# An encoder layer on eight cores: plain f32 products, two-bank keys and values, and a reordered first stage

**Profile.** One profiled execution on the slowest core, in us unless ns is written; L12 is line 12 of the kernel. 1 busy time (PEld: TensorE's weight loads), 2 busy tenths in 40 slices (PEclk: granted clock), 3 DMA queues, 4 the chain that ended last, 5 costly groups with the idle time before them and its releaser, 6 DMA issues.

```text
span 559.8 us, 9673 instructions; the slowest of 8 cores (546.1 to 559.8 us)
## 1 busy us (share of the span) xinstructions
PE 505.0 (90%) x3852; PEld 493.7 (88%) x3852; DVE 329.9 (59%) x628; ACT 302.4 (54%) x501; POOL 320.9 (57%) x151
## 2 busy tenths in 40 slices
PE   2697888998988999998798879999999999999994
PEld 2597788998988999998697769899999999999993
DVE  3979789889376695226767753565555555500025
ACT  5585684763565522126677335476666666643343
POOL 0563569887234343233631446678888888888850
PEclk9797768888888899999789979999999999999997
DMA  8989972006521412202423424446666555556622
GB/s 249 293 191 270 277 264 77 0 1 180 193 76 59 130 39 76 76 2 65 114 66 129 151 76 151 150 148 192 181 186 186 185 177 181 188 159 193 203 85 75
DMA packets 23948, 79.69 MB, mean 142 GB/s; under 512 B 2880, under 2 KB 6368, under 8 KB 23520
## 3 DMA queue, kind: packets, MB, share of 16 engines
q1 hardware_dynamic: 23904, 79.09, 46.1%
HBM read 78.03 MB, written 1.05 MB: 141 GB/s over the span
## 4 chain that ended last, share of the span: by engine, by line
PE 63%; DVE 13%; ACT 7%; DMA 7%; issue 5%; POOL 3%; SPq 0%; DVEq 0%; ACTq 0%
PE psum L1199 44%; PE psum L1492 11%; DMA w_raw<-in_weights 4%; PE psum L1255 4%; ACT w L935 2%; POOL w L471 2%; DMA st<-in_x_all 2%; DVE mixf L835 1%; PE psum L1257 1%; ACT comb L947 1%; DVE rt L607 1%; PE psum L1383 1%; DVE hc L829 1%; DVE prob L766 1%; DVE comb L550 1%
## 5 line engine op out<-in xcount | busy, mean ns | idle before, releaser
L471 POOL TENSOR_TENSOR w<-w_raw,w 128x1024 fp32r<-128x1024 f32 x112 | 269.5, 2412 | 194.4 <-ACT w L935 194.1
L935 ACT ACTIVATE w<-w_raw 128x1024 fp32r<-128x1024 f32 x114 | 120.3, 1056 | 103.6 <-PE psum L1199 46.7
L1199 PE MATMUL psum<-hc,w 128*128 128x258 f32 (+1 forms) x864 | 125.8, 311 | 23.0 <-DVE hc L538 10.7
L1199 PEld LDWEIGHTS psum<-hc,w 128*128 128x128 f32 x864 | 121.3, 219 | 25.3 <-issue 10.7
L1199 PE MATMUL psum<-h,w 128*128 128x258 f32 x1056 | 128.5, 284 | 1.0 <-POOL w L471 1.0
L1199 PEld LDWEIGHTS psum<-h,w 128*128 128x128 f32 x1056 | 128.1, 189 | 1.2 <-POOL w L471 1.2
L1492 PE MATMUL psum<-hid,w 128*128 128x256 f32 x528 | 62.9, 280 | 0.8 <-DVE w L514 0.7
L1492 PEld LDWEIGHTS psum<-hid,w 128*128 128x128 f32 x528 | 62.4, 188 | 1.2 <-DVE w L514 0.9
L1199 PE MATMUL psum<-ho,w 128*128 128x272 f32 (+1 forms) x384 | 48.7, 287 | 0.0
L858 DVE TENSOR_TENSOR upf<-psum,rstd 128x258 f32<-128x258 f32 x44 | 18.7, 426 | 49.7 <-PE psum L1199 49.6
L1199 PEld LDWEIGHTS psum<-ho,w 128*128 128x128 f32 x384 | 47.4, 196 | 0.5 <-issue 0.5
(11 more groups left out here) (171 smaller groups left out, 670.2 us busy)
## 6 DMA issues: line engine op xcount, KB each, us to landing
w_raw<-in_weights SPq DMA_DIRECT2D x114, 512.0 KB, 4.5
st<-in_x_all SPq DMA_DIRECT2D x16, 512.0 KB, 10.3
bias<-in_bias SPq DMA_DIRECT2D x16, 220.0 KB, 2.8
comb<-in_x_outer SPq DMA_DIRECT2D x1, 1920.0 KB, 12.0
tab_raw<-in_tab SPq DMA_DIRECT2D x1, 1040.0 KB, 10.1
gates<-in_x_own SPq DMA_DIRECT2D x2, 516.0 KB, 8.2
x<-in_x_own SPq DMA_DIRECT2D x1, 1032.0 KB, 5.5
out_y<-y SPq DMA_DIRECT2D x4, 256.0 KB, 2.3
```

What stands on the lines that cost most here:

```text
L471: G.tensor_tensor(place(s, 1)[..., cols], source(s)[..., cols], f32(place(s, 0))[..., cols], ALU.subtract).then_inc(w_tail, 1)
L935: nc.scalar.activation(place(s, 0), source(s), ACT.Copy).then_inc(w_head, 1)
L1199: last = mm(dst, left(x, k), right(z, k), start=start and n == 0 and (x, z) == SPLIT[0], stop=stop and n == len(ks) - 1 and (x, z) == SPLI ...
```

**Timings so far.**

- time, median of 3 executions: 561.43 us (557.8 to 562.6)
- the profiled execution: 561.88 us, its slowest core's span 559.8 us
- spans of the 8 cores: 546.1 to 559.8 us
- busy, PE / DVE / ACT / POOL: 505.0 / 329.9 / 302.4 / 320.9 us
- the chain that ended last: PE 63%, DVE 13%, ACT 7%, DMA 7%, issue 5%, POOL 3%

**Task.**

```python
def hybrid_layer(x, norm1_g, w_in, b_gate, rpb, w_fa, w_nb, w_out, norm2_g, w_up, conv_w, conv_b, w_down):
    h = rms_norm(x, norm1_g)
    u_f, q, k, v, g = jnp.split(h @ w_in, [o1, o2, o3, o4], axis=-1)
    g = jax.nn.sigmoid(g.reshape(b, s, N_BRANCHES, D_MODEL) + b_gate)
    # fourier_mix: jnp.fft.fft2(ug, axes=(1, 3), norm="ortho").real, 4 groups of 128 channels
    a_branch = fourier_mix(u_f) @ w_fa
    # 8 heads of 64; each query sees 8 rows x 16 columns around it, softmax with a relative bias
    n_branch = neighbourhood_attention(q, k, v, rpb) @ w_nb
    x = x + (g[:, :, 0] * a_branch + g[:, :, 1] * n_branch) @ w_out
    up = depthwise_conv_seq(rms_norm(x, norm2_g) @ w_up, conv_w, conv_b)
    val, gate = jnp.split(up, 2, axis=-1)
    return x + (jax.nn.silu(gate) * val) @ w_down      # a final rms_norm follows
```

**Modification.** Five things are changed.

1. The DFT over positions takes `comb` and its table as plain f32, in one product of 130 columns instead of those two, without heads and tails; four PSUM banks of one tile each replace the pairs of banks, and the sum by VectorE after each tile goes.
2. v and the probabilities stay plain f32, and their product is one f32 product instead of three; the copies out of PSUM alternate between ScalarE and VectorE.
3. For v and k the 480 outer tokens form one product in one bank and the 256 own ones another, own first; VectorE takes the results out in 10 (v) and 3 (k) cuts instead of 7 and 2.
4. The `conv`, `edge`, `mask` and bias loads no longer wait for the DFT's last results.
5. In the first stage ScalarE makes all squares of the tokens, the core's own norm is summed by 8 f32 products of TensorE instead of by VectorE and one product, the token norms pass through PSUM, and the loads, squares, roots and scalings of the tokens stand earlier among the weight units.

```diff
...
-COUNTS = (("gate", 16), ("q", 3), ("dft", 16), ("q_last", 1), ("u", 4), ("fa", 4), ("v", 4), ("k", 4), ("nb", 4), ("out", 8),
...
-        DVE_SQUARES = 2
...
-        TOKENS_AFTER = {1: (0, 1), 2: (2, 3), 3: (4,), 4: (5,), 5: (6,), 6: (7,), 8: (8,), 9: (9, 10), 10: (11,), 12: (12, 13),
-                        13: (14, 15)}
-        TABLES_AFTER = 15
-        SQUARES_AFTER = {0: (3,), 1: (4,), 2: (5,), 3: (6, 7), 6: (8, 9), 7: (10, 11), 10: (12,), 11: (13, 14), 12: (15,)}
...
+                        11: (15,)}
+        TABLES_AFTER = 14
+        SQUARES_AFTER = {0: (3,), 1: (4, 5), 2: (6,), 3: (7,), 4: (8,), 5: (9, 10), 6: (11,), 7: (12,), 8: (13, 14), 9: (15,)}
+        ROOT_AFTER, SCALE_AFTER, SPLIT_AFTER = (0, 3, 6, 9), (1, 4, 7, 10), 14
...
+        def tile_norm(j):
+            return ps[:, 4, j * FOLD:(j + 1) * FOLD]
...
-            def tile_square(part):
-                dve.wait_ge(st_in[part], 16)
-                after(V.tensor_tensor_reduce(out=comb[:, NT - 1, part], in0=st[:, 0, part], in1=st[:, 0, part], scale=1.0,
-                                             scalar=0.0, op0=ALU.mult, op1=ALU.add,
-                                             accum_out=norm_small[:, 0, part:part + 1]))
-            tile_square(0)
-            dve.wait_ge(sq_done, 1)
-            V.tensor_reduce(tmp[:, 0], sq_c.rearrange("p k t -> p t k"), AX.X, ALU.add).then_inc(sumsq_in, 1)
-            tile_square(1)
             dve.wait_ge(sum_mm, 1)
             norm(N_OWN, ps[:, 7, 0:HALO], tmp[:, 1], tmp[:, 2], tmp[:, 3], rstd_c[:, :])
             after(V.tensor_copy(rstd_w[:, LEFT:LEFT + OWN], rstd_c[:, 1:1 + OWN]))
...
             def norm_tile(i):
-                sumsq, mean, root, t, r = (norm_small[:, j] for j in range(5))
-                dve.wait_ge(sq_done, 1 + FOLD * (i + 1) - DVE_SQUARES)
-                norm(N_TILE + i, sumsq, mean, root, t, r)
+                sumsq, guess, root, t, r = (norm_small[:, j] for j in range(5))
+                mean, guess_ps, factor = (tile_norm(j) for j in range(3))
+                dve.wait_ge(sq_done, 1 + FOLD * (i + 1))
+                if i:
+                    dve.wait_ge(combined, 4 * (i - 1) + 2)
+                V.tensor_scalar(mean, sumsq, 1.0 / D, EPS, ALU.mult, ALU.add).then_inc(mean_done, 1)
+                dve.wait_ge(root_done, N_TILE + i + 1)
+                V.reciprocal(guess, root)
+                after(V.reciprocal(guess_ps, root))
+                after(V.tensor_tensor(t, guess, guess_ps, ALU.mult))
+                after(V.tensor_tensor(t, t, mean, ALU.mult))
+                after(V.tensor_scalar(factor, t, -0.5, 1.5, ALU.mult, ALU.add))
+                after(V.tensor_tensor(r, guess, factor, ALU.mult))
                 ready(tile_rstd)
...
             def dft_tail(d):
                 m, cs = divmod(d, 2)
                 dve.wait_ge(at_head, d + 1)
-                V.scalar_tensor_tensor(at[:, 1, cs, m], dft_sum[:, d % 2], g1[:, m:m + 1], f32(at[:, 0, cs, m]), ALU.mult,
-                                       ALU.subtract).then_inc(at_tail, 1)
-            for s in range(FIRST["dft"], FIRST["dft"] + RING):
-                w_tails(s)
-            for d in range(DFT_UNITS):
-                dve.wait_ge(unit_done, FIRST["dft"] + d + 1)
-                if d >= 2:
-                    dve.wait_ge(at_tail, d - 1)
-                V.tensor_reduce(in_order(dft_sum[:, d % 2]), dft_out(d), AX.X, ALU.add).then_inc(dft_done, 1)
-                if d:
-                    dft_tail(d - 1)
-                if d + RING < DFT_UNITS:
-                    w_tails(FIRST["dft"] + d + RING)
+                V.scalar_tensor_tensor(in_order(at[:, 1, cs, m]), dft_out(d), g1[:, m:m + 1], in_order(f32(at[:, 0, cs, m])),
+                                       ALU.mult, ALU.subtract).then_inc(at_tail, 1)
+            for d in range(DFT_TILES):
+                dft_tail(d)
...
             for m in range(HEADS // 2):
                 dve.wait_ge(unit_done, FIRST["v"] + m + 1)
-                low, high = (ps[:, b] for b in kv_banks(m))
...
                 cuts = []
                 for h in range(HALVES):
                     keys = dst[:, h * KEYS:(h + 1) * KEYS].rearrange("p (r c) -> p r c", c=KC)
                     cols = slice(KEY_COL0[h], KEY_COL0[h] + KC)
-                    top = ROW_WIN // 2
+                    top, bottom = ROW_WIN // 2, ROW_WIN // 2 + OWN_ROWS
                     scale = window_rows(rstd_w)[:, :, cols]
-                    cuts.append((keys[:, 0:top], low[:, COL_WIN:LEFT].rearrange("p (r c) -> p r c", c=GRID_W)[:, :, cols],
-                                 scale[:, 0:top]))
-                    cuts.append((keys[:, top:], high[:, 0:(KEY_ROWS - top) * GRID_W].rearrange(
-                        "p (r c) -> p r c", c=GRID_W)[:, :, cols], scale[:, top:]))
+                    for rows, src in ((slice(top, bottom), own[:, 0:OWN]), (slice(0, top), outer[:, COL_WIN:LEFT]),
...
                 for j in range(3):
-                    i = 3 * m + j
-                    dve.wait_ge(v_head, i + 1)
-                    dst, src = v_place(m, j, 1), v_turn(m, j)
-                    V.tensor_tensor(dst, src, f32(v_place(m, j, 0)), ALU.subtract).then_inc(v_tail, 1)
+                    if not v_by_act(m, j):
+                        dve.wait_ge(v_turned, 3 * m + j + 1)
+                        V.tensor_copy(v_place(m, j), v_turn(m, j)).then_inc(v_dve, 1)
...
-            def p_tail(n):
-                dve.wait_ge(pT_head, n + 1)
+            def p_copy(n):
                 t, r = divmod(n, 2)
-                V.tensor_tensor(pT[0:CHUNK, t % 2, 1, :, r], turned(n), f32(pT[0:CHUNK, t % 2, 0, :, r]),
-                                ALU.subtract).then_inc(pT_tail, 1)
+                dve.wait_ge(p_turned, n + 1)
+                if t >= 2:
+                    dve.wait_ge(o_mm, t - 1)
+                V.tensor_copy(pT[0:CHUNK, t % 2, :, r], turned(n)).then_inc(pT_dve, 1)
...
             head(2)
-            tile_square(2)
-            square_root(N_OWN, tmp[:, 2], tmp[:, 1])
...
                 if m == 0:
-                    pe.wait_ge(sumsq_in, 1)
-                    column_sum(7, tmp[:, 0], HALO)
+                    pe.wait_ge(sq_done, 1)
+                    for k in range(KD):
+                        ins = mm(ps[:, 7, 0:HALO], ones[:, :], sq_c[:, k], start=k == 0, stop=k == KD - 1)
+                    ins.then_inc(sum_mm, 1)
...
                 query(m)
-            pe.wait_ge(tab_tail, 2)
-            pe.wait_ge(tab_tail_dve, 1)
+            pe.wait_ge(tab_in, 16)
             pe.wait_ge(mean_done, N_TILE + NT)
-            for d in range(DFT_UNITS):
-                cs = d % 2
-                left = unit(FIRST["dft"] + d)
-                if d >= 2:
-                    pe.wait_ge(dft_done, d - 1)
+            for d in range(DFT_TILES):
+                m, cs = divmod(d, 2)
+                if d < 2:
+                    pe.wait_ge(combined, 4 * NT - (0 if cs else 2))
+                if d >= 4:
+                    pe.wait_ge(at_tail, d - 3)
                 for r in range(2):
-                    dst = ps[:, 4 + 2 * (d % 2) + r]
                     for n in range(NT):
-                        last = n == NT - 1
-                        mm(dst[:, 0:2 * HALF_K], left(0, 2 * n + r), tab[:, n, 2 * cs + r].rearrange("p a k -> p (a k)"),
-                           start=n == 0, stop=last)
-                        ins = mm(dst[:, 0:HALF_K], left(1, 2 * n + r), tab[:, n, 2 * cs + r, 0], start=False, stop=last,
+                        ins = mm(ps[:, 4 + d % 4, r * HALF_K:(r + 1) * HALF_K], comb[:, n, 2 * cs + r, m * P:(m + 1) * P],
+                                 position_table(tab)[:, n, 2 * cs + r], start=n == 0, stop=n == NT - 1,
...
             for kind in ("v", "k"):
                 for m in range(HEADS // 2):
                     left = unit(FIRST[kind] + m)
-                    low, high = kv_banks(m)
-                    if m < 2 and kind == "v":
+                    outer, own = kv_banks(m)
+                    if m == 1 and kind == "v":
+                        pe.wait_ge(mean_done, N_OUTER + 1)
+                    elif m and kind == "v":
+                        pe.wait_ge(v_f, V_CUTS * (m - 1))
+                    elif kind == "k":
+                        pe.wait_ge(v_f, V_CUTS * min(m + 3, 4))
+                        if m >= 2:
+                            pe.wait_ge(k_f, K_CUTS * (m - 1))
+                    three(ps[:, own, 0:OWN], left, lambda z, k: hc[:, z, k, 1:1 + OWN], range(KD))
+                    if m == 0 and kind == "v":
                         pe.wait_ge(xo_tail, KD)
-                        if m:
-                            pe.wait_ge(mean_done, N_OUTER + 1)
-                    elif kind == "v":
-                        pe.wait_ge(v_f, 7 * (m - 1))
-                    else:
-                        pe.wait_ge(v_f, 7 * min(m + 3, 4))
-                        if m >= 2:
```

(76 more changed lines are left out.)

168 lines of the change are left out of this document (76 added, 92 removed).

**Forecast.** TensorE was taken to set the order around the change. DFT wait and start -4, v and k -8.5, attention -1.5 and v's copies -1.5 us sum to -15.5 us, giving 546 us, range 536 to 556.

**After the run.** Run time went down by 2.8%.

| | before | changed |
|---|---|---|
| time, median of 4 executions each | 560.71 us | 543.28 us (541.59 to 547.09) |
| ratio, 95% interval | | 0.9715 (0.964 to 0.979) |
| spans of the 8 cores, profiled execution | 546.1 to 559.8 us | 527.7 to 541.8 us |
| once more, on one chip, 7 and 4 executions | 557.84 us | 542.81 us, ratio 0.9726 (0.9699 to 0.9754) |

The account below looks back on a forecast made before the run.

Parts of the forecast that it names:

- v and k: Products for v and k: 192 of 272 columns (26.6 us) and 192 of 208 (23.3) become 192 of 480 (41 us), -8.5 us.
- The DFT's products: Position DFT on TensorE: 128 pairs of products, 34.3 us, become 128 plain f32 products costing again about 34 us.
- The way into and out of the DFT: Before the DFT: no 1.8 us wait for the operands' split, and a start perhaps 2 us earlier still, -4 us.
- the 1.8 us of waiting for the split: Before the DFT's products: TensorE's 1.8 us wait for the split of its operands goes, part of the -4 us.
- The reordered first stage: First loads and squares: reordered, they let the DFT start perhaps 2 us earlier, since the token chain ends sooner.
- Attention and v's own copies: Attention: 96 split products become 32 of f32, shorter handover, -1.5 us; v's own copies, -1.5 us more.
- The way to the slower side: f32 products don't overlap weight loads: DFT 78 us, kernel about 590; milder form 568; slower by over 1%, chance 0.08.

**Why the prediction was right in its time and wrong in three of its steps.**

The time was forecast at 546 us and came out at 543.28, and the sum of -15.5 us at -17.4. The main cause of the gain is the Fourier transform over positions (DFT) in plain f32: put into the kernel before by itself (with its banks, and loads that no longer wait for it) it took 549.01 us against 559.08, 10 of the 17 us, 8 to 12 by the interval. That the sum of the forecast came within 3 us was luck: its steps erred by about as much in opposite directions. The transform gave 10 us that were not in it, its start came 8 us later than forecast, and v and k gave 3 us where 8.5 were forecast.

**The DFT's products: forecast 34 us before and after, so no gain; 6.8 us were gained.** The cost of an f32 product was right in kind: two instructions, each as long as one split product of twice the columns. Wrong was what had held the stretch before on most cores. The forecast took the slowest core's row, 31.23 of 33 us busy, for the stage's limit everywhere, and overlooked its clock, 0.81. The same 30 us of the kernel before on core 0, then on the slowest, core 3 (busy us of PE, PEld, DVE, ACT, POOL; clock):

```profile
97.00:127.00 30.00, 27.16 (x223) 26.12 (x222) 29.32 (x46) 20.04 (x28) 19.89 (x14) 1.00 0.00 1
```

```profile
97.00:127.00 30.00, 30.00 (x227) 30.00 (x226) 25.55 (x47) 20.38 (x28) 25.12 (x15) 0.81 0.00 1
```

On core 3, and on core 2 beside it, TensorE did hold the stretch, and for such a core the forecast was about right: the old DFT lasted 34.1 us on core 3 and 35.4 on core 2, and the plain one, where a core of the changed kernel with the old load order had 0.81, 34.0. But on core 0 the old DFT lasted 35.6 us at the higher clock, with TensorE pausing and VectorE busy 29.32 of 30 us. With half of TensorE's instructions there left out it still took 32.7 us on core 0, VectorE busy 31.30 of 32 and TensorE waiting 13.1. VectorE's three tasks for each of 16 tiles, its share of the split, the sum of the two halves and the tail of the result, set the pace of about 2.2 us a tile. The tail, whose tensors both lay in SBUF, took between 0.47 and 2.0 us there, while GpSimd split its half beside it. The change takes away the first two tasks and leaves a tail that reads PSUM, 0.487 us a tile; TensorE then runs its 256 instructions without a pause in 28.7 us.

**The way into and out of the DFT: forecast 4 us off its start; the start came 4.0 later, and the handover behind it 3.0 earlier.** With the DFT changed alone its start came at 90.8 us instead of 93.7, so the 1.8 us of waiting for the split, and a little more, were gained as forecast. The forecast missed the handover. VectorE, which set the pace, was still two tiles behind when TensorE had done its last product of the DFT, and its last three tails took 1.8, 1.8 and 2.6 us; on core 0 of the kernel before (start, length; idle before it and for what):

```profile
128.59 3.08 PE L1199 MATMUL psum<-hc,w 128*128 128x258 f32 x24
136.07 4.24 PE L1199 MATMUL psum<-at,w 128*128 128x258 f32 x18 [4.40 <-DVE at L626]
```

The last query unit covers 3.08 us of VectorE's lag and 4.40 are left. In each kernel with the plain DFT the gap is that unit's own 3.0 us (3.3 on a core at 0.81). So the main cause, VectorE's work per tile, gave 6.8 us in the stretch and 3.0 behind it.

**The reordered first stage: forecast about 2 us of gain; it costs 9 us by its order.** With the old order put back alone the changed kernel took 533.84 us instead of 542.81, on the same chip, and with the whole first stage put back 536.97. That holds where the clock stays up: in another run of the same kernel with the old order, on another chip, the transform began 10.8 us earlier than in the changed kernel too, but two to four cores fell to a mean clock near 0.92 in each execution, and the time was 543.22 us. The row that the forecast had no eye for is the wait of the queue that starts the loads. Core 0 of the changed kernel: the starts of SyncE's loads, in time (start, length, line), L404 the weights, L427 the tokens.

```profile
28.13 0.33 SPq L404 DMA_DIRECT2D w_raw<-in_weights  x1
38.28 0.33 SPq L427 DMA_DIRECT2D st<-in_x_all  x1
38.66 0.43 SPq L404 DMA_DIRECT2D w_raw<-in_weights  x1
...
42.92 0.63 SPq L404 DMA_DIRECT2D w_raw<-in_weights  x1
55.41 0.33 SPq L427 DMA_DIRECT2D st<-in_x_all  x1
55.78 0.43 SPq L404 DMA_DIRECT2D w_raw<-in_weights  x1
```

And TensorE on the same core (start, length; idle before it and for what):

```profile
50.45 7.92 PE L1168 MATMUL psum<-hc,w 128*128 128x258 f32 x48 [6.74 <-POOL w L468]
58.71 3.17 PE L1168 MATMUL psum<-hc,w 128*128 128x258 f32 x24 [0.34 <-POOL w L468]
66.53 8.26 PE L1168 MATMUL psum<-hc,w 128*128 128x258 f32 x48 [4.65 <-POOL w L468]
```

From 28.46 to 38.28 and from 43.55 to 55.41 us the queue starts nothing. A token load stands at its head and waits until VectorE has folded the tile whose buffer it takes; the loads of weights stand behind it, though their buffers are free or come free. TensorE runs dry at 43.7 us and again at 61.9 (the two long waits of the lines above). On all eight cores the queue waits 19.9 to 24.8 us at token loads in the changed kernel, and at most 0.3 with the old order, in which they stand further back. TensorE's waits for GpSimd's tails of the gate and query weights are 18.9 us on core 0 of the changed kernel and 10.0 with the old order. And the tokens needed no earlier start: with the old order too TensorE went from its query units into the DFT without a pause, so the tokens were ready in time.

The other half of the stage's part did gain something: with the old order, squares on ScalarE and the own norm by TensorE started the DFT at 87.1 us, and without them at 89.8; the times were 533.84 and 536.97 us, with intervals of the ratios that touch.

**v and k: forecast -8.5 us; about 3 came.** Fewer, wider products did save TensorE's time, but the term was sized wrong. A product of 480 columns took 216 ns from start to start, and 215 were forecast. The base was too dear: the 139 and 121 ns for 272 and 208 columns were busy time divided by the count, which holds the way of each group's last product through the array, and from a core whose clock was 0.96 in that stretch. From start to start the two take 125 and 112 ns at full clock (medians), so 192 of each save 4.0 us. Of these 1.1 go to a new wait of TensorE for VectorE, which has 13 cuts to make instead of 9, and 2.9 are left: core by core (median) the stretch takes 69.4 us in the kernel before and 66.6 in the changed one. The table makes it 4.3, as its medians mix cores of the kernel before at two clocks. With v and k put back alone the changed kernel took 546.27 us, 3 more. Fewer columns than 208 would save nothing more: a product of 16 columns takes 112 ns too. The Trainium skill, "TensorE: Matmul & The Clock Gate", section on LDWEIGHTS, prices a load at its columns over 1.2 GHz, 107 ns for 128; the 112 ns are within 5% of that estimate. That the weight load is this floor was not tried by itself.

**Attention and v's own copies: forecast -3 us; alone they gave 3.8.** TensorE lost what was forecast, 15.1 us for 13.3, and attention with its handovers still got 2.4 us shorter, the turn of v 1.3.

**The way to the slower side, f32 products that don't overlap their loads:** 0.31 us for each was forecast for it, 0.112 came. The 16 instructions that this price was read from stood in pairs alone between other work, so that little of their way through the array was hidden; and they had 258 columns, the DFT's 130.

The parts as measured alone sum to -10.1 (DFT), -3 (v and k), -3.8 (attention) and +5.8 (first stage), 11 of the 15 to 17 us. The rest of some 4 us no run isolates; 2.0 to 2.4 of it lie in the last feed-forward products, whose code is the same.

**What to carry to other kernels.**

A stretch in which TensorE is busy all the time on one core is not bounded by it until the same stretch has been read on a core with another clock: if the faster clock doesn't shorten it, another engine holds it, and its per-tile sum of work tells which. A load that must wait for a buffer holds every load behind it in the same queue, so it belongs behind those that can start at once; starting the tokens earlier gained nothing here and cost 9 us where the clock stayed up. And the price of a product is read from start to start, on one clock: busy time divided by the count made v and k look 3 us dearer than they were, and the lower clock another 1.

**What the runs showed of the hardware.**

- **A granted clock of 0.81 comes to some cores and not to others, and what it costs depends on the kernel.** In one of four executions of the changed kernel with the old order, cores 0, 1, 6 and 7 had it through the DFT, where others had 1.00 (an f32 instruction added 132 ns and 111), and the time was 540.84 us instead of 533.60 to 534.04. The changed kernel itself had two such cores in one of its first four executions, the longest, 547.09 us. In the kernel before, on the same chip, two executions with such cores took 557.40 and 558.53 us and the five without 556.60 to 559.03; in its profiled execution the DFT took 34.1 and 35.4 us on the two cores at 0.81 and 35.0 to 36.7 on the six others, where VectorE held it. The Trainium skill, "TensorE: Matmul & The Clock Gate", section on the HAM clock gate, knows a third state of 13/16 of the clock, set by a limit on current, and has it take a whole die. The level agrees with the rows. The extent does so only in part, and the measurement decides: in the changed kernel with the whole first stage put back, all four cores of one die stood at a mean clock of 0.916 to 0.921 in three of four executions, but here two cores of each die had it and the other two not. What sets it off in one execution and not in the next wasn't found.
- **VectorE's tail of the DFT's result took from 0.47 to 2.56 us for the same 258 columns in the kernel before.** It read both of its tensors from SBUF; the sum of the two halves beside it, which reads PSUM, took 0.68 to 0.70 every time (core 0, 16 of each). The longest three tails, 1.8 to 2.6 us, stood behind the DFT, while GpSimd split weights all the time. In the changed kernel the tail reads PSUM for one of the two and took 0.486 to 0.489 us each time. That GpSimd is the reason was not tried by itself.
- **The same 528 products took 62.6 to 62.9 us in all kernels with the tiles at the addresses of before, and 60.6 to 60.9 us in all with the new ones** (core 0 of each; idle time 0.8 to 1.0 us). The first line is the kernel before, the second the changed one:

```profile
L1492 PE MATMUL psum<-hid,w 128*128 128x256 f32 x528 | 62.6, 279 | 0.8 <-DVE w L514 0.6 <-POOL w L471 0.2
```

```profile
L1463 PE MATMUL psum<-hid,w 128*128 128x256 f32 x528 | 60.8, 277 | 0.8 <-DVE w L505 0.5 <-POOL w L468 0.3
```

With plain v and probabilities but the old addresses it was 62.9 us, so it isn't those copies. That it is the addresses (the tiles behind `halo_pT` lie 128 bytes lower on each partition) was argued from this and not tried by itself.
